# One level of Strassen's scheme in the down projection of an MLP

**Profiler page.** The page is one execution under the profiler, slowest core; times in us unless marked ns, Lnnn a source line. Parts: engine busy times, 40 slices in busy tenths (PEclk is TensorE's granted clock), DMA queues, the critical chain, the costliest instruction groups (busy, mean ns, idle before and its releaser), DMA issues.

```text
span 1779.7 us, 34978 instructions
## 1 busy us (share of the span) xinstructions
PE 1663.0 (93%) x15277; PEld 1495.5 (84%) x15277; DVE 885.4 (50%) x1778; ACT 517.0 (29%) x1047; POOL 331.8 (19%) x302
## 2 busy tenths in 40 slices
PE   5999889977889878999899999999999999999998
PEld 5998879967778756677699999999988888899996
DVE  5970352125453557677543644444444445444447
ACT  5312232112222345666521422221111111122212
POOL 2010022022120035777400011111000000011110
PEclk8989999978698779999999999999999999999999
DMA  4110112110412010000121011111011111011102
GB/s 147 36 39 1 45 59 97 51 47 3 109 27 69 4 72 1 2 1 2 35 92 48 25 60 48 48 48 39 34 48 48 48 48 48 27 45 48 48 24 101
DMA packets 30403, 81.03 MB, mean 46 GB/s; under 512 B 6330, under 2 KB 17194, under 8 KB 24970
## 3 DMA queue, kind: packets, MB, share of 16 engines
q1 hardware_dynamic: 29466, 77.65, 13.1%
q0 software_dynamic: 784, 1.14, 0.3%
HBM read 70.76 MB, written 10.12 MB: 45 GB/s over the span
## 4 chain that ended last, share of the span: by engine, by line
PE 49%; DVE 1%; ACT 0%; issue 0%
PE ps L394 16%; PE ps L396 16%; PE ps L395 16%; PE ps L3302 1%; PE ps L3303 1%; PE ps L3248 0%; PE ps L3269 0%; PE ps L3270 0%; DVE mlp_xn L3153 0%; DVE x L3181 0%; ACT mlp_hid_hi_raw L3030 0%; DVE w_lo L3116 0%; ACT mlp_w_hi L3023 0%; PE ps L3238 0%; DVE x L3126 0%
## 5 line engine op out<-in xcount | busy, mean ns | idle before, releaser
L394 PE MATMUL ps<-mlp_mix_hi,mlp_w_hi 128*128 128x360 f32 (+1 forms) x768 | 252.5, 329 | 0.0
L396 PE MATMUL ps<-mlp_mix_hi,w_lo 128*128 128x360 f32 (+1 forms) x768 | 252.3, 328 | 0.0
L395 PE MATMUL ps<-mixT_lo,mlp_w_hi 128*128 128x360 f32 (+1 forms) x768 | 251.5, 327 | 0.0
L3126 DVE TENSOR_TENSOR x<-x,ps 128x512 f32<-128x512 f32 (+1 forms) x288 | 180.7, 655 | 137.6 <-PE ps L396 136.9
L3106 POOL TENSOR_TENSOR mlp_rect<-mlp_rect 128x360 f32<-128x360 f32 (+1 forms) x96 | 77.6, 808 | 775.3 <-ACT mlp_rect L3048 775.3
L3048 ACT ACTIVATE mlp_rect<-ps 128x360 f32<-128x360 f32 (+1 forms) x96 | 45.5, 474 | 553.7 <-PE ps L396 550.9
L394 PE MATMUL ps<-mlp_w_hi,mlp_hid_hi_lo 128*128 128x512 f32 x512 | 202.1, 395 | 0.0
L396 PE MATMUL ps<-mlp_w_hi,mlp_hid_lo 128*128 128x512 f32 x512 | 202.1, 395 | 0.0
L395 PE MATMUL ps<-w_lo,mlp_hid_hi_lo 128*128 128x512 f32 x512 | 202.1, 395 | 0.0
L2883 POOL TENSOR_SCALAR pa_probs<-pa_probs,dg_gate 128x640 f32<-128x640 f32 (+7 forms) x96 | 158.9, 1669 | 86.2 <-DVE dg_gate L2797 86.2
L3166 DVE TENSOR_TENSOR mlp_hid_lo<-mlp_rect,mlp_hid_hi_lo 128x368 fp32r<-128x368 f32 (+1 forms) x64 | 53.1, 830 | 234.8 <-ACT mlp_hid_hi_lo L3054 234.8
(11 more groups left out here) (501 smaller groups left out, 3370.9 us busy)
## 6 DMA issues: line engine op xcount, KB each, us to landing
w_raw<-in_w_up SPq DMA_DIRECT2D x16, 1024.0 KB, 4.9
w_raw<-in_w_down SPq DMA_DIRECT2D x16, 1024.0 KB, 4.9
feat_raw<-in_w_feat SPq DMA_DIRECT2D x12, 512.0 KB, 3.5
uT<-in_w_token SPq DMA_DIRECT2D x4, 1056.0 KB, 5.0
ck<-in_cache_nsa SPq DMA_DIRECT2D x16, 256.0 KB, 3.4
w_raw<-in_w_out SPq DMA_DIRECT2D x4, 1024.0 KB, 6.2
x<-in_x_prompt SPq DMA_DIRECT2D x4, 1024.0 KB, 8.2
out_y_p<-x SPq DMA_DIRECT2D x8, 512.0 KB, 2.6
```

The costliest lines, as they stand in the source:

```text
L394: pe.matmul(out, lhs[0], rhs[0], start=first, stop=False)
L395: pe.matmul(out, lhs[0], rhs[1], start=False, stop=False)
L396: return pe.matmul(out, lhs[1], rhs[0], start=False, stop=last)
L3126: dve.tensor_tensor(part, part, bank, ALU.add).then_inc(done, 1)
```

**Timings so far.**

| | before |
|---|---|
| median of 3 runs | 1782.53 us (1780.0 to 1791.57) |
| profiled execution: its time / its span | 1781.47 us / 1779.7 us |
| PE busy over the span | 1663.0 us (93%) |
| DVE / ACT / POOL busy over the span | 885.4 / 517.0 / 331.8 us |
| from 1200 to 1300 us (MLP groups): PE, DVE, ACT, POOL busy | 100.00, 48.46, 19.42, 9.51 us |
| granted TensorE clock from 1200 to 1300 us | 1.00 |
| from 1770 to 1775 us: PE, DVE busy | 2.08, 4.58 us |
| chain of waits | PE 49%, the rest at most 1% each |

**Reference program.**

```python
def rmsnorm(x, g):
    xf = x.astype(jnp.float32)
    y = xf * lax.rsqrt(jnp.mean(xf * xf, axis=-1, keepdims=True) + NORM_EPS)
    return (y * g.astype(jnp.float32)).astype(x.dtype)
...
    x = x + mix @ p['w_out']
    h2 = rmsnorm(x, p['ln2'])
    x = x + jnp.square(jax.nn.relu(h2 @ p['mlp_up'])) @ p['mlp_down']
...
    y_prompt = rmsnorm(xp, ln_f)
    y_sample = rmsnorm(xs, ln_f)
```

**Change tried.** The down projection of 15 of the 16 groups is written as a 2x2 block product: rows are the two halves of the prompt tokens (512 each), the inner blocks are the group's two feature blocks of 128, and columns are the two output halves. Strassen's seven products replace the eight block products. Each of the seven is 4 token tiles by 3 matmuls of 512 columns. VectorE forms the sums of hidden blocks (`a_sum`) and of weight blocks (`b_sum`), 512 columns each; ScalarE rounds and VectorE subtracts for the low part. The seven products are accumulated over the 15 groups in seven buffers of their own: four corners of `x2` and three buffers `extra`. VectorE combines ("folds") them once: 8 additions before the first group to prepare one corner, 8 after each of two products of the last Strassen group, and 16 after the last product. The last group's down projection is plain, with 6 matmuls a unit, as before. Up units of the next group stand between the products. The hidden values are kept in float32 and split per product, in place of once per group; the square moves from GpSimd to ScalarE. The sampled tokens keep 8 matmuls a group, with a sum of their own. The tiles 0 to 3 are finished first in the last group, then the sampled rows, then tiles 4 to 7.

The diff, cut to its core:

```diff
...
-        starts = [[u for u, unit in enumerate(units) if unit[0] == q][0] for q in range(len(phases))]
+        ORDER = (3, 5, 2, 4, 1, 6, 7)
+        LEFT = {1: ((0, 0), "+", (1, 1)), 2: ((1, 0), "+", (1, 1)), 3: ((0, 0),), 4: ((1, 1),), 5: ((0, 0), "+", (0, 1)),
+                6: ((1, 0), "-", (0, 0)), 7: ((0, 1), "-", (1, 1))}
+        RIGHT = {1: ((0, 0), "+", (1, 1)), 2: ((0, 0),), 3: ((0, 1), "-", (1, 1)), 4: ((1, 0), "-", (0, 0)), 5: ((1, 1),),
+                 6: ((0, 0), "+", (0, 1)), 7: ((1, 0), "+", (1, 1))}
+        LAST = [((0, 0), (0, 1)), ((0, 1), (1, 1)), ((1, 0), (0, 0)), ((1, 1), (1, 0))]
+        SIGN = {"+": ALU.add, "-": ALU.subtract}
+
+        def left(n):
+            return LEFT[ORDER[n % 7]] if n < FAST else LAST[n - FAST][:1]
+
+        def right(n):
...
+        units = [("op", c, t, 0) for c in range(OUT_CHUNKS) for t in range(TILES)]
+        OPS = len(units)
+        units += [("up", 0, b, f) for b, f in ups_of(0)]
+        step_end = []
+        for n in range(FAST):
+            g, i = divmod(n, 7)
+            if i < 6:
+                units.append(("up", g + 1) + ups_of(g + 1)[i])
+            units += [("fast", n, t, 0) for t in range(4)]
+            if i in (1, 3):
+                units.append(("sample", g, 1 if i == 1 else 0, n))
+            step_end.append(len(units))
+        units += [("plain", 0, t, 1) for t in range(4)] + [("plain", 0, t, 0) for t in range(4)]
+        units += [("sample", NG - 1, y, 0) for y in (0, 1)] + [("plain", 1, t, y) for t in range(4) for y in (0, 1)]
+        at = {unit: u for u, unit in enumerate(units)}
...
+        def a_slot(n):
+            if n == FAST + 3:
+                return w_hi[1][:, :HALF], w_lo[:, 1, :HALF], w_raw[:, 1, :HALF]
+            return a_hi[:, n % 3, :], a_lo[:, n % 3, :], a_sum[:, n % 3, :]
+
+        def b_slot(n):
+            return b_hi[:, n % 4, :], b_lo[:, n % 4, :], b_sum[:, n % 4, :]
...
+        def target(n, t):
+            name = ORDER[n % 7]
+            if name in (1, 4, 5):
+                return extra[:, {5: 0, 4: 1, 1: 2}[name], t, :]
+            return corner({7: (0, 0), 3: (0, 1), 2: (1, 0), 6: (1, 1)}[name], t)
+
...
+                def round_left(n):
+                    if n >= 3:
+                        act.wait_ge(product, free_after(n))
+                    if len(left(n)) > 1:
+                        act.wait_ge(a_summed, n + 1)
+                        source = a_slot(n)[2]
+                    else:
+                        act.wait_ge(hid_ready, hid_needed(n))
+                        source = hid_block(n, left(n)[0])
+                    act.activation(a_slot(n)[0], source, ACT.Copy).then_inc(a_hi_made, 1)
...
-            @block.gpsimd
-            def _(pool):
-                for u, (q, kind, g, b, f) in enumerate(units):
-                    if kind == "up":
-                        pool.wait_ge(rectified, rank[u])
-                        part = rect[:, (rank[u] - 1) % 2, :GROUPS_N[b][1]]
-                        pool.tensor_tensor(part, part, part, ALU.mult).then_inc(rect_squared, 1)
 
             @block.vector
...
+                def correct_corner():
+
+                    for t in range(4):
+                        dve.tensor_tensor(corner((1, 1), t), corner((1, 1), t), corner((1, 0), t), ALU.add).then_inc(folded, 1)
+                    for t in range(4):
+                        dve.wait_ge(folded, t + 1)
+                        dve.tensor_tensor(corner((1, 1), t), corner((1, 1), t), corner((0, 1), t), ALU.subtract).then_inc(folded, 1)
...
-                    dve.tensor_tensor(hid_hi[:, g % 2, f, TOK:PADT], part[:, n:], hi[:, n:], ALU.subtract).then_inc(hidden_lo, 1)
+                    if n >= 3:
+                        dve.wait_ge(product, free_after(n))
+                    dve.wait_ge(hid_ready, hid_needed(n))
+                    x, sign, y = left(n)
+                    dve.tensor_tensor(a_slot(n)[2], hid_block(n, x), hid_block(n, y), SIGN[sign]).then_inc(a_summed, n + 1 - summed["a"])
+                    summed["a"] = n + 1
...
+                def rest_of_left(n):
+                    hi, lo, total = a_slot(n)
+                    source = total if len(left(n)) > 1 else hid_block(n, left(n)[0])
+                    dve.wait_ge(a_hi_made, n + 1)
+                    dve.tensor_tensor(lo, source, hi, ALU.subtract).then_inc(a_lo_made, 1)
...
+                def add_fast(n, t):
+                    u = at["fast", n, t, 0]
+                    dst, bank = target(n, t), m.ps[:, bank_of(u), :]
+                    dve.wait_ge(product, u + 1)
...
+                        dve.wait_ge(folded, folds_done["minus 2", t])
+                    dve.tensor_tensor(dst, dst, bank, ALU.add).then_inc(added, 1)
...
+                def add_plain(half, t, y):
+                    u = at["plain", half, t, y]
...
+                        pass
+                    dve.tensor_tensor(dst, dst, m.ps[:, bank_of(u), :], ALU.add).then_inc(added, 1)
...
+                def fold(key, c, source, sign, before, last):
+
+                    for t in range(4):
+                        if before:
+                            dve.wait_ge(folded, folds_done[before, t])
+                        dve.wait_ge(added, last)
...
+                correct_corner()
...
+                five, four, one = (lambda t, e=e: extra[:, e, t, :] for e in range(3))
+                for n in range(FAST):
+                    g, i = divmod(n, 7)
+                    sum_left(n + 2)
+                    sum_right(n + 2)
+                    if i == 0:
+                        sum_sample(g)
+                    if i == 1:
+                        rest_of_up(g + 1, 1)
+                    if i == 4 and g + 2 < NG:
+                        rest_of_up(g + 2, 0)
+                    rest_of_left(n + 2)
+                    rest_of_right(n + 2)
+                    if i == 0:
+                        rest_of_sample(g)
+                    for t in range(4):
+                        add_fast(n, t)
+                    if i in (1, 3):
+                        add_sample(g, 1 if i == 1 else 0, n)
+                    if n == FAST - 6:
+                        fold("plus 3", (1, 1), lambda t: corner((0, 1), t), "+", None, fast_done(FAST - 7))
+                        fold("minus 5", (0, 0), five, "-", None, fast_done(FAST - 6))
+                    if n == FAST - 5:
+                        fold("minus 2", (1, 1), lambda t: corner((1, 0), t), "-", "plus 3", fast_done(FAST - 5))
+                        fold("five", (0, 1), five, "+", "plus 3", fast_done(FAST - 6))
+                for n in (FAST + 2, FAST + 3):
+                    rest_of_left(n)
+                    rest_of_right(n)
+                sum_sample(NG - 1)
+                rest_of_sample(NG - 1)
+                fold("four", (1, 0), four, "+", "minus 2", fast_done(FAST - 4))
+                fold("left four", (0, 0), four, "+", "minus 5", fast_done(FAST - 1))
+                fold("left one", (0, 0), one, "+", "left four", fast_done(FAST - 1))
+                fold("one", (1, 1), one, "+", "minus 2", fast_done(FAST - 1))
+                for half, t, y in [unit[1:] for unit in units if unit[0] == "plain" and unit[1] == 0]:
+                    add_plain(half, t, y)
+                    if y == 0:
+                        if t:
+                            final_variance(t - 1)
+                            if t == 1:
+                                dve.wait_ge(fin_gain_loaded, 16)
+                            final_normalise(t - 1)
+                for y in (0, 1):
+                    add_sample(NG - 1, y, 0)
+                final_variance(3)
+                final_normalise(3)
...
                             turn(TS - 1 + v)
                         continue
-                    if u == starts[q]:
-                        pe.wait_ge(hidden_lo, UPS * (g + 1))
-                    whi, wlo = (t[:, s, :].rearrange("p (f n) -> p f n", f=FT)[:, :, 512 * y:512 * y + 512] for t in (w_hi, w_lo))
-                    for f in range(FT):
-                        if x < TS:
-                            last = triple(pe, bank, (hid_hi[:, g % 2, f, cols(x)], hid_lo[:, g % 2, f, cols(x)]),
-                                          (whi[:, f, :], wlo[:, f, :]), f == 0, f == FT - 1)
+                    if kind == "sample":
+                        pe.wait_ge(samp_lo_made, g + 1)
+                        if g < NG - 1:
+                            n = 7 * g
+                            pairs = [(0, n), (2, n + 1)] if x else [(2, n + 2), (1, n + 3)]
                         else:
-                            pe.matmul(bank, hid_hi[:, g % 2, f, SEQ:PADT], whi[:, f, :], start=f == 0, stop=False)
-                            last = pe.matmul(bank, hid_hi[:, g % 2, f, SEQ:PADT], wlo[:, f, :], start=False, stop=f == FT - 1)
+                            pairs = [(0, FAST), (1, FAST + 1)] if x else [(0, FAST + 2), (1, FAST + 3)]
```

(203 more changed lines are left out.)

151 lines of the change are left out of this document (98 added, 53 removed).

**Effect.** Change in run time: -1.5%.

| | before | after |
|---|---|---|
| median of 4 runs each | 1786.43 us (1780.0 to 1791.57) | 1756.53 us (1750.2 to 1768.89) |
| profiled execution: its time / its span | 1781.47 / 1779.7 us | 1756.58 / 1754.8 us |
| from 1200 to 1300 us: PE, DVE, ACT busy | 100.00, 48.46, 19.42 us | 100.00, 85.20, 35.98 us |
| one group of the MLP, start to start | 48.11 us | 44.985 us |
| last group's down phase to the end of the span | 31.95 us | 49.47 us |

The ratio of after to before is 0.9847, 95% interval 0.9816 to 0.9879: faster by 1.2 to 1.8%. The lower four lines are read from the two profiled executions. Their parts add up: 15 groups at -3.13 us are -46.9, the end +17.5, and +2.9 is left for waits at the start and in the last Strassen group, together -26.5 us.

The account below looks back on a forecast made before the run. The prediction took TensorE to bound the kernel's MLP, before and after the change. Its terms, -42 for matmuls removed, +16 at the end and +3 for late folds and longer start, gave -23, so 1760 us, range 1747 to 1785.

Parts of the forecast that it names:

- The matmuls taken away are all on the path: MLP groups: 12 fewer 512-column matmuls in 15 groups, at 0.232 us each, save 41.8 us, if VectorE keeps up.
- VectorE keeps up: MLP groups: VectorE's work grows from about 23 to about 40 us a group, under the 45.5 us TensorE needs.
- The end gives time back: After the last Strassen product: VectorE's folds, additions and normalisations make 48 us where about 32 were, +16 us.
- The additions in the last Strassen group and the longer start: Last Strassen group and MLP start: the late folds and the longer start cost about +3 us.
- The way to slower: MLP groups: 512-column subtractions at 1.17 us make VectorE bound at 53 us, about 1870 us; slower by over 1%: 0.13.

**Why the prediction was right.**

The main cause of the outcome: TensorE bounds the MLP before and after, and each of 15 groups does 12 fewer matmuls of 512 columns. A group went from 48.11 to 44.985 us, 46.9 us over 15 groups. Over a third of that, 17.5 us, is given back at the end, where VectorE alone works off what Strassen's scheme has left over, and 2.9 us go to waits at the start and in the last Strassen group. Left are 26.5 us of 779.3 us in the profiled executions, and a measured ratio of 0.9847 (0.9816 to 0.9879).

- **The matmuls taken away are all on the path** (predicted 41.8 us). Right as a mechanism: with 12 matmuls a group put back in the changed kernel, and no other work, each group grew by 2.725 us to 47.71 us and the kernel took 1794.91 us, a ratio of 1.0071 to the kernel before. The term was sized 5 us too small, 0.34 us a group, because it was taken that the other matmuls keep their distance. Those of 512 columns now start 0.229 us apart instead of 0.232; 92 of them a group make about 0.3 us. Why is open. It is not the number of matmuls that go to one bank, since the 12 matmuls put back, which make six to a bank instead of three, came only 0.227 us apart.
- **VectorE keeps up** (predicted about 40 us of work a group against TensorE's 45.5). Right: its work is 38.2 us and TensorE has no wait for it in the steady groups. But comparing work with TensorE's time overstates the slack. With 3.2 us of VectorE work added, a group took 45.9 us, with 6.4 us added 49.1 us; both say that VectorE's round takes 42.7 us, so the slack is 2.3 us and not the 6.8 us that it is idle. The 4.5 us between are, as far as its list of waits in the changed kernel tells (5.3 us a group for ScalarE, 1.4 for TensorE), waits for ScalarE that its order of instructions can't fill. 3.1 us of them are one wait, met twice a group: with the up weights' low part taken behind the low parts of the product's operands, the kernel with 6.4 us added went from 49.1 to 46.0 us a group.
- **The end gives time back** (predicted +16 us, the last phase 48 us against 32). It is 49.5 against 31.95 us, +17.5. That VectorE sets it was right; that the size came so near is in part luck, for the terms named (16 late additions 10 us, 20 from PSUM 13, eight normalisations 12) make 35 us, and the other 13 of the 48 had no term. The changed kernel's timeline has them: 7.7 us before the late additions, 9.8 us for these, 28.2 us from the first plain addition to the end of the last normalise, and 3.8 us to the end of the span. Without the 16 additions behind the last product (9.71 us) it was 40.5 us; without the 16 in the last Strassen group as well, 37.0 us, and TensorE's waits there were gone too. So 8.9 us are late additions, 3.6 us the backlog that the earlier ones leave, and 5.0 us of the phase remain without any of them. Of these, 3.9 us come because VectorE first finishes the last product's additions and the last operands' low parts, and starts on the plain phase's additions 5.0 us behind the last product where the kernel before took 1.1; 1.0 us is that they and the normalisations take 28.2 us in place of 27.2.
- **The additions in the last Strassen group and the longer start, +3 us** by the prediction: 2.9 us. The prediction also has that group end some 4 us late, which does not go with a term of 3; without its 16 additions it and the groups before it took 1.3 us less. Another 1.3 us is TensorE's wait for the first up weights' low part, which now comes in two halves of its own.
- **The way to slower** did not happen. It was VectorE at the pace of the kernel before's hidden-value subtractions, 0.838 us for 368 columns; the prediction did not expect this pace, since those ran beside GpSimd's squares. In the changed kernel, where GpSimd does nothing in the MLP, the 512-column ones took 0.69 us. The trace of the kernel before has both cases for the same instruction, 296 columns, first beside GpSimd and then alone (its timeline):

```profile
1243.20 0.79 POOL L3106 TENSOR_TENSOR mlp_rect<-mlp_rect 128x360 f32<-128x360 f32 x1 [3.18 <-ACT mlp_rect L3048]
1243.55 0.76 DVE L3169 TENSOR_TENSOR mlp_hid_lo<-mlp_rect,mlp_hid_hi_lo 128x296 fp32r<-128x296 f32 x1 [3.14 <-ACT mlp_hid_hi_lo L3054]
...
1244.56 0.47 DVE L3169 TENSOR_TENSOR mlp_hid_lo<-mlp_rect,mlp_hid_hi_lo 128x296 fp32r<-128x296 f32 x1
```

It takes 0.76 us while GpSimd works and 0.47 us when it doesn't. The first also follows a wait for ScalarE, but in the changed kernel subtractions behind such a wait take 0.69 us like the others. The Trainium skill (SBUF — State Buffer, "SBUF: two separate sides") says that a VectorE instruction with two SBUF inputs and a GpSimd instruction that reads SBUF lock each other out; the trace agrees in the direction, though the first one took only 0.29 us more, with the two side by side for 0.44 us. Whether VectorE keeps up because the squares moved to ScalarE is not shown, since no run puts them back. The way to slower had all 24 operations of 512 columns a group meet GpSimd, but its squares were six of 0.79 us a group, 4.8 us in all; at 0.29 us for each that meets an instruction they would cost about 1.7 us a group, an estimate from this pair of rows, and the slack is 2.3 us. The Trainium skill (VectorE: DVE Perf Modes, "The TRN2 errata — SBUF-src ops pay a fixed extra latency per instruction") has 691 ns for a float32 tensor_tensor of 512 columns; the trace agrees, with 684 to 690 ns.

The two sizing errors, 5 us too little gain and 1.5 us too little loss, partly cancel: the sum was -23 us, the profiled executions show -26.5 us.

**What to carry to other kernels.**

Fewer matmuls pay one for one where TensorE has no gap; what a scheme such as Strassen's leaves to combine should be placed where the other engine has slack, since 16 additions behind the last product cost 8.9 of their 9.7 us, and the 16 between the products of the last Strassen group 4.8 us (without them too, the kernel's MLP took 13.8 us less in place of 8.9). An engine's slack is not its idle time: add a known load to it and see when the period moves, which here gave 2.3 us where 6.8 us were idle. A wait in the middle of an in-order queue (here VectorE for ScalarE's rounding, 1.7 us twice a group) costs nothing until the queue becomes the limit, and then nearly all of it counts (3.1 of 3.4 us).

**What the hardware showed that was not expected.**

After waits of 2 to 3 us TensorE ran at the lower clock for a while, in the changed kernel only after it had come back at the full one. There it was idle 3.27 us before 1723.56 us:

```profile
1719.90 0.39 PE L396 MATMUL ps<-mlp_w_hi,mlp_a_lo 128*128 128x512 f32 x1
1723.56 0.50 PE L3585 MATMUL ps<-mlp_w_hi,mlp_samp 128*128 128x512 f32 x1 [3.27 <-DVE x L3397]
...
1725.91 0.63 PE L394 MATMUL ps<-mlp_w_hi,mlp_a_hi 128*128 128x512 f32 x1
1726.34 0.63 PE L395 MATMUL ps<-w_lo,mlp_a_hi 128*128 128x512 f32 x1
...
1728.69 0.40 PE L395 MATMUL ps<-w_lo,mlp_a_hi 128*128 128x512 f32 x1
```

Matmuls of 512 columns start 0.43 us apart from 1725.1 to 1728.1 us (the granted clock from 1725 to 1730 is 0.66, so 1.2 GHz for most of it) and 0.23 us apart before and after. The same happened behind a wait of 2.07 us that ended at 1707.56 us, after 0.6 us of matmuls. Eight matmuls took 3.4 us in place of 1.8. Without the 16 late additions, a wait of 2.06 us was followed by the lower clock at once (0.54 and 0.43 us from start to start), and with the 12 matmuls put back so was one of 4.49 us. By the timeline it cost nothing here, since VectorE set the end; a kernel whose TensorE sets it would pay more for such a wait than its length.
